# A two-layer encoder kernel: RWKV mask products, zero-state products, halves of widening products, mLSTM heads and the residual, reordered

**Trace summary.** One profiled execution on the slowest core, in us unless ns is written; L12 is line 12 of the kernel. 1 busy time (PEld: TensorE's weight loads), 2 busy tenths in 40 slices (PEclk: granted clock), 3 DMA queues, 4 the chain that ended last, 5 costly groups with the idle time before them and its releaser, 6 DMA issues.

```text
span 1826.1 us, 64816 instructions
## 1 busy us (share of the span) xinstructions
PE 1730.9 (95%) x29342; PEld 1520.0 (83%) x29342; DVE 728.3 (40%) x1818; ACT 367.9 (20%) x858; POOL 2.9 (0%) x12
## 2 busy tenths in 40 slices
PE   7999988999999999998898999999999999989997
PEld 6887877577777788787667999999999999989986
DVE  6976746211020397674525232222322232222324
ACT  5443412011000554341203000000000000000001
POOL 0000000000000000000000000000000000000000
PEclk9999999999999999999999999999999999999999
DMA  8323212524344332322185999999999999999995
GB/s 316 118 97 116 93 49 79 220 104 162 148 146 152 139 116 103 110 92 69 49 322 218 420 426 426 426 426 426 426 426 426 426 424 415 400 369 418 426 426 214
DMA packets 55111, 473.28 MB, mean 259 GB/s; under 512 B 5280, under 2 KB 5568, under 8 KB 20960
## 3 DMA queue, kind: packets, MB, share of 16 engines
q1 hardware_dynamic: 53456, 463.49, 63.2%
q10 hardware_dynamic: 1184, 5.75, 0.9%
q0 software_dynamic: 368, 2.64, 0.3%
HBM read 470.80 MB, written 1.06 MB: 258 GB/s over the span
## 4 chain that ended last, share of the span: by engine, by line
PE 76%; DMA 16%; DVE 3%; issue 3%; ACT 2%; SPq 0%; DVEq 0%; ACTq 0%
PE bank L1103 17%; DMA ring<-in_moe 15%; PE bank L875 11%; PE bank L1023 9%; PE bank L539 9%; PE bank L925 8%; PE bank L945 4%; PE bank L907 3%; PE bank L889 3%; PE bank L1050 2%; PE bank L702 1%; PE bank L1093 1%; PE bank L679 1%; PE bank L689 1%; PE bank L784 1%
## 5 line engine op out<-in xcount | busy, mean ns | idle before, releaser
L1103 PE MATMUL bank<-arena,ring 128*64 128x80 f32 (+2 forms) x8192 | 307.0, 233 | 20.2 <-DMA ring<-in_moe 12.4
L1103 PEld LDWEIGHTS bank<-arena,ring 128*64 128x64 f32 x8192 | 291.4, 137 | 27.7 <-issue 14.2
L2079 DVE TENSOR_TENSOR arena<-arena,bank 128x80 f32<-128x80 f32 (+2 forms) x224 | 52.9, 236 | 515.4 <-ACT arena L1394 515.4
L1394 ACT ACTIVATE arena<-bank 128x80 f32<-128x80 f32 (+3 forms) x246 | 61.4, 250 | 893.9 <-PE bank L1103 705.5
L875 PE MATMUL bank<-xT,ring 128*128 128x256 f32 x1024 | 227.7, 381 | 0.0
L1103 PE MATMUL bank<-arena 128*64 128x80 f32 (+2 forms) x6144 | 223.3, 232 | 1.2 <-DVE arena L2121 0.6
L875 PEld LDWEIGHTS bank<-xT,ring 128*128 128x128 f32 x1024 | 192.9, 190 | 30.6 <-issue 5.0
L1103 PEld LDWEIGHTS bank<-arena 128*64 128x64 f32 x6144 | 214.9, 137 | 3.7 <-issue 1.1
L1023 PE MATMUL bank<-arena,ring 128*64 128x80 f32 (+2 forms) x4096 | 163.1, 232 | 2.5 <-issue 2.5
L539 PE MATMUL bank<-xT,ring 128*128 128x256 f32 x704 | 156.9, 384 | 8.0 <-DMA ring<-in_w_in 8.0
L1023 PEld LDWEIGHTS bank<-arena,ring 128*64 128x64 f32 x4096 | 153.1, 137 | 7.4 <-issue 3.3
(11 more groups left out here) (414 smaller groups left out, 1509.0 us busy)
## 6 DMA issues: line engine op xcount, KB each, us to landing
ring<-in_moe SPq DMA_DIRECT2D x128, 1536.0 KB, 16.7
arena<-in_moe SPq DMA_DIRECT2D x96, 1536.0 KB, 15.8
ring<-in_ffn SPq DMA_DIRECT2D x22, 1536.0 KB, 6.5
ring<-in_w_gate SPq DMA_DIRECT2D x32, 1024.0 KB, 4.9
ring<-in_w_in SPq DMA_DIRECT2D x14, 1536.0 KB, 6.4
ring<-in_w_branch SPq DMA_DIRECT2D x8, 1024.0 KB, 4.8
ring<-in_w_out SPq DMA_DIRECT2D x8, 1024.0 KB, 5.9
arena<-ml_rows ACTq DMA_DIRECT2D x4, 512.0 KB, 4.6
```

The source lines that it names most:

```text
L1103: last = mm(bank[c:c + STRIP, g * CAP:g * CAP + n], w[:, at:at + STRIP], rhs[:, kt, 0:n], start=(kt == 0), stop=(kt == KT - 1), skip_group ...
L1394: f(ff_sl[:, i % 2, 0:n], bank[:, 0:n], ACT.Silu).then_inc(S["h_silu"], 1)
L2079: tt_(ACTIVE_H[:, i, 0:PLACES[e]], ff_sl[:, s % 2, 0:PLACES[e]], bank[:, CAP:CAP + PLACES[e]], ALU.mult)\
```

**Starting point.**

- time, median of 3 runs: 1824.56 us (1823.58 to 1826.01)
- the profiled execution, its own time: 1827.94 us
- its span: 1826.1 us
- PE busy: 1730.9 us (95%)
- DVE busy: 728.3 us (40%)
- ACT busy: 367.9 us (20%)
- chain that ended last: PE 76%, DMA 16%, DVE 3%, issue 3%, ACT 2%
- L702 waits put down to issue, to ACT L1302: 2.4 us, 1.0 us
- L754 waits for ACT L1345, L518 waits for DVE L1906: 2.2 us, 1.8 us
- one matmul group of a gate (L875, 32 matmuls): 7.07 to 7.27 us
- a quarter of a widening product (L889, 8 matmuls): 1.89 to 1.99 us, undisturbed
- mLSTM `weights(0)` (L1854) and `exponents(1)` (L1846) on DVE, layer 1: 1.23 us and 1.67 us
- RWKV masks to the end of mLSTM's reads: 178.51 to 317.2 us (layer 0), 776.66 to 914.6 us (layer 1)

**Computes.**

```python
p = x @ w_in[l] + b_in[l]
branches = (attention_mixer(...), rwkv7_mixer(...), s5_mixer(...), mlstm_mixer(...))
merged = jnp.zeros_like(x)
for n in range(N_BRANCH):
    merged = merged + jax.nn.sigmoid(x @ w_gate[l, n] + b_gate[l, n]) * (branches[n] @ w_branch[l, n])
x = layer_norm(ALPHA * x + merged @ w_out[l], ln1_g[l], ln1_b[l])
...
x = layer_norm(ALPHA * x + ff, ln2_g[l], ln2_b[l])

# RWKV, one step of one direction, the state starts at zero
sa = jnp.einsum('bhvk,bhk->bhv', state, -kk_t)
state = state * w_t[:, :, None, :] + sa[..., None] * kka_t[:, :, None, :] + v_t[..., None] * k_t[:, :, None, :]
y_t = jnp.einsum('bhvk,bhk->bhv', state, r_t)
```

**Patch.**

- RWKV: gate (0, 3)'s first half goes ahead of the wait for the features and the mask products, in bank 6; its second half stays behind them. On VectorE the level blocks of the next level are made ahead of the current level's update instead of after it.
- RWKV recurrence: at step 0 the state is zero, so its products with it are left out, and z is made before level 5's products and copied by ScalarE there. `branch(L, 0, (s,))` is split: one half into the step's wait, the other behind the step. The mean's subtraction is one instruction instead of two, and goes ahead of the last `products(L, 0, ...)`.
- mLSTM: VectorE does `rwkv_out` ahead of `weights(0)` and `exponents(1)`; TensorE does `branch(L, 1, (h,))` ahead of `reads(h)` for all h, and gate (3, 1) to (3, 3) follow reads 1 to 3.
- Merge: the residual's products go ahead of mLSTM's widening product, which gets banks 6 and 7; the output projection waits for each quarter of the merged sum instead of for all four.

```diff
@@ -309,7 +309,7 @@
         rw_S2 = area(4352, 2, 4, HD)
-        rw_Z, rw_U, rw_T = area(4864, 4, HD), area(5120, 4, HD), area(5376, 4, HD)
+        rw_Z, rw_U, rw_T = area(9472, 4, HD), area(5120, 4, HD), area(5376, 4, HD)
         rw_Y = area(8448, 2, T)
@@ -641,6 +641,7 @@
                 gate(L, 0, 2)
+                gate(L, 0, 3, (0,), bank=6)
                 pe.wait_ge(S["rw_feat"], L + 1)
@@ -652,7 +653,27 @@
                             if ch == NCH - 1:
-                                fill(last)
+                                fill(last, ("rwM", L, dp, k))
+
+                lanes = lambda s: [(dp, (s if dp < 2 else NCH - 1 - s), h) for dp in range(4) for h in (0, 64)]
+
+                def parts(*works):
+
+                    for at in range(0, 8, 2):
+                        for b, s, lhs, rhs, start, stop in works:
+                            for dp, ch, h in lanes(s)[at:at + 2]:
+                                last = mm(b[h:h + 64, dp * 64:(dp + 1) * 64], lhs(dp, ch, h), rhs(dp, ch, h),
+                                          start=start and dp == 0, stop=stop, skip_group_check=True)
+                    return last
+
...
 
@@ -664,11 +685,14 @@
                     if lev in FILL_GATES:
-                        gate(L, *FILL_GATES[lev])
+                        gate(L, *FILL_GATES[lev], *(() if lev else ((1,),)))
                     if lev == ROWS_LEVEL + 1:
                         ml_rows(L)
                     if lev == 0:
                         continue
+                    if lev == 5:
+                        z = open_bank(("rwZ", L, 0), "rw_Z")
+                        fill(parts((z, 0, MM(2), V, True, True)), ("rwZ", L, 0))
                     for d in range(2):
@@ -690,39 +714,24 @@
                 pe.wait_ge(S["rw_tok"], 8 * (L + 1))
-                pe.wait_ge(S["rw_XT"], 12 * (L + 1))
-
...
-
-                z, y = open_bank(("rwZ", L, 0), "rw_Z"), open_bank(("rwY", L, 0), "rw_Y")
-                inc(parts((z, 0, MM(2), V, True, False), (y, 0, V, MM(3), True, False)), "rw_from_V")
-                pe.wait_ge(S["rw_from_V"], L + 1)
+                y = open_bank(("rwY", L, 0), "rw_Y")
+                y_now = [(y, 0, V, MM(3), True, False)]
                 for s in range(NCH):
                     more = s < NCH - 1
                     state, U = lane(rw_S2[:, s % 2, :, :]), lane(rw_U)
                     if more:
                         b = open_bank(("rwS", L, s), "dve_freed", bank=6 + s % 2)
-                    pe.wait_ge(S["rw_S"], NCH * L + s + 1)
-                    k_state = [(b, s, Kt, V, True, False)] if more else []
-                    fill(parts(*k_state, (z, s, AR(0), state, False, True)), ("rwZ", L, s))
+                        k_state = [(b, s, Kt, V, True, False)]
+                    else:
+                        k_state = []
+                    if s:
+                        pe.wait_ge(S["rw_S"], NCH * L + s + 1)
+                        fill(parts(*k_state, (z, s, AR(0), state, False, True)), ("rwZ", L, s))
+                        branch(L, 0, (s,), (0,))
+                    else:
+                        parts(*k_state)
+                        parts(*y_now)
+                        pe.wait_ge(S["rw_XT"], 12 * (L + 1))
                     u = open_bank(("rwU", L, s), "rw_U")
@@ -730,21 +739,24 @@
                     fill(parts(*z_next, (u, s, XT, lane(rw_Z), True, True)), ("rwU", L, s))
-                    parts((y, s, state, AR(1), False, False))
+                    if s:
+                        parts((y, s, state, AR(1), False, False))
                     here, y_next = (y, s, U, MM(1), False, True), []
                     if more:
                         y = open_bank(("rwY", L, s + 1), "rw_Y")
                         y_next = [(y, s + 1, V, MM(3), True, False)]
+                    if not s:
+                        branch(L, 0, (s,), (0,))
                     pe.wait_ge(S["rw_U"], NCH * L + s + 1)
                     if more:
                         fill(parts((b, s, Bt, U, False, True)), ("rwS", L, s))
                     fill(parts(*y_next, here), ("rwY", L, s))
-                    branch(L, 0, (s,))
+                    branch(L, 0, (s,), (1,))
 
             def rwkv_mean(L):
 
                 pe.wait_ge(S["rw_Y"], NCH * (L + 1))
-                b = open_bank(("rwmu", L), "dve_freed")
+                b = open_bank(("rwmu", L), "rw_yc")
                 fill(mm(b[:, :], C("mean64"), rw_Y.rearrange("p a b -> p (a b)"), start=True, stop=True))
@@ -823,12 +835,11 @@
                     both = [open_bank(("mlS", L, 2 * j + i), "ml_S") for i in range(2)]
-                    for st in range(2):
-                        for i, o in enumerate((0, 64)):
+                    for i, o in enumerate((0, 64)):
+                        for st in range(2):
                             last = mm(two(both[i])[:, st, :], ml_qk[o:o + 64, 2 + j, st * P:(st + 1) * P],
                                       ml_qk[o:o + 64, j, :], start=True, stop=True)
-                            if st:
-                                fill(last)
+                        fill(last)
 
@@ -848,16 +859,12 @@
                 for h in range(4):
-                    if h == 0:
-                        reads(h)
                     branch(L, 1, (h,))
-                    if h:
-                        reads(h)
+                    reads(h)
                     if h == 0:
                         scores(1)
-                    if h < 2:
-                        gate(L, 3, h + 1)
-                gate(L, 3, 3)
+                    else:
+                        gate(L, 3, h)
                 pe.wait_ge(S["ml_h"], 4 * (L + 1))
@@ -866,39 +873,49 @@
 
-            def gate(L, br, k):
-
-                w = unit_wait(pe, ("gate", L, br, k))
-                b = open_bank(("gate", L, br, k), "mg_gate")
-                for q in range(2):
+            def gate(L, br, k, halves=(0, 1), bank=None):
+
+                name = ("gate", L, br, k)
+                if 0 in halves:
+                    unit_wait(pe, name)
+                    open_bank(name, "mg_gate", bank=bank)
+                w, b = stream[units[name]][2], banks[job_at[name]]
+                for q in halves:
                     for kt in range(KT):
                         last = mm(two(b)[:, q, :], w[:, q, kt * P:(kt + 1) * P], xT[:, kt, :],
                                   start=(kt == 0), stop=(kt == KT - 1))
-                fill(last)
-                unit_ends(("gate", L, br, k), "bank_filled")
-
-            def branch(L, br, quarters):
+                if 1 in halves:
+                    fill(last, name)
+                    unit_ends(name, "bank_filled")
+
+            def branch(L, br, quarters, halves=(0, 1), bank=None):
 
                 w = unit_wait(pe, ("branch", L, br))
                 done, n = BRANCH_DONE[br]
                 pe.wait_ge(S[done], n * (L + 1))
                 for k in quarters:
-                    b = open_bank(("br", L, br, k), "mg_sum")
-                    for q in range(2):
+                    if 0 in halves:
+                        open_bank(("br", L, br, k), "mg_sum", bank=bank)
+                    b = banks[job_at["br", L, br, k]]
+                    for q in halves:
                         for ct in range(2):
                             last = mm(two(b)[:, q, :], w[:, ct, (2 * k + q) * P:(2 * k + q + 1) * P],
                                       brT[:, br, ct, :], start=(ct == 0), stop=(ct == 1))
-                    fill(last, ("br", L, br, k))
-                unit_ends(("branch", L, br), "bank_filled")
+                    if 1 in halves:
+                        fill(last, ("br", L, br, k))
+                if 1 in halves:
+                    unit_ends(("branch", L, br), "bank_filled")
+
+            def out_residual(L):
+                align(2 * 4)
+                for k in range(4):
+                    residual(open_bank(("out", L, k), "ln_z"), k // 2, k % 2, True)
 
             def out_projection(L):
-                align(2 * 4)
-                b = [open_bank(("out", L, k), "ln_z") for k in range(4)]
-                for k in range(4):
-                    residual(b[k], k // 2, k % 2, True)
-                pe.wait_ge(S["mg_done"], 4 * (L + 1))
+                b = [banks[job_at["out", L, k]] for k in range(4)]
                 for u in range(4):
                     w = unit_wait(pe, ("out", L, u))
+                    pe.wait_ge(S["mg_done"], 4 * L + u + 1)
                     order = [(c, k) for c in range(2) for k in range(4)]
@@ -1112,7 +1129,11 @@
                 mlstm(L)
-                branch(L, 3, range(4))
+                out_residual(L)
+                for k in range(4):
+                    if k >= 2:
+                        pe.wait_ge(S["mg_sum"], sums_done(L, 3, k - 2))
+                    branch(L, 3, (k,), bank=6 + k % 2)
                 out_projection(L)
@@ -1292,12 +1313,16 @@
                             continue
```

(39 more changed lines are left out.)

**Forecast.** Both mixer stages were taken as bound by TensorE, with short waits for VectorE or ScalarE. Waits of 32.6 us plus about 4 us of clock, less 5 us of new waits, net 31 to 32 us: 1793 us, range 1785 to 1807.

**Outcome.** The edit saved 1.7% of the run time.

| | before | after |
|---|---|---|
| time, median (range) | 1825.28 us (1823.58 to 1828.69, 4 runs) | 1795.09 us (1792.70 to 1798.03, 4 runs) |
| the profiled execution, its own time and its span | 1827.94 us, 1826.1 us | 1794.48 us, 1792.7 us |
| PE busy | 1730.9 us (95%) | 1720.6 us (96%) |
| matmul instructions | 29342 | 29278 |

The ratio is 0.9833, with a 95% interval of 0.9812 to 0.9854: 30 us faster, 27 to 34 us by the interval. The two profiled spans lie 33.4 us apart.

A forecast was written before the change was run, and what follows sets the result against it.

The forecast's parts named there:

- Which resource: Both mixer stages: TensorE bounds them, running almost without a break, with short waits for VectorE or ScalarE.
- The waits themselves: Both layers' mixers: TensorE's waits filled with work of other branches, 32.6 us in sum.
- The wait for the RWKV features: Ahead of the mask products: 5.6 us over both layers, to go whole behind a 7 us gate put in front.
- The waits before the widening products: Mixers, both layers: of 8.0 us, 7.5 go; RWKV output leaves 2.9 us of mLSTM work, residual covers last mLSTM step.
- the doubling levels: Of 8.3 us of waits before them, about 6.5 should go, as level blocks no longer stand behind the transpose.
- the recurrence: 5.0 us of waits for ScalarE and 3.4 us beside them, covered by half a widening product; 6.5 us taken.
- New waits: Allowance of 5 us: first two mLSTM reads 4 us apart instead of 13.6, half a gate less behind the masks.
- The clock: Low clock after two of the waits: filling the waits should give back about 4 us over both layers.
- No matrix product is removed: Mixer stages: the change was said to remove no matrix product and only take away waits.
- The sum: 32.6 us of waits, about 4 us of clock, 5 us allowed for new waits: net 31 to 32 us.
- The expert stage: Full on the DMA side, but later loads wait for TensorE's progress, so an earlier start moves the end as much.
- The slower side: Mixers lose 0.08 of the clock, 26 us; reads' short distance and pinned banks cost 10: about 1829 us; slower 0.03.

**Why the prediction was right.**

The forecast was 1793 us, 31 to 32 us less than before; measured were 1795.09 against 1825.28 us, 30 us less. The main cause is that work of other branches and a better order on VectorE take away short waits of TensorE in the two mixer stages (31.7 us of waits gone, 7.8 us new), and that with the waits the stretches at a low clock behind them are gone (8.6 us; over the mixers the granted clock rose from 0.96 to 1.00). Putting back four parts of the reordering together (the old mLSTM order, the whole gate (0,3) behind the mask products, VectorE's level blocks behind each update, attention's widening products whole) brought the kernel to 1820.43 us, 25 of the 30 us. The mechanism was forecast; several of its terms were off. Term by term:

- **Which resource.** That the mixers are bound by TensorE, with short waits for VectorE and ScalarE, held. The stages that do not belong to the mixers kept their length: the expert stage took 848.5 us before and 848.85 us after.
- **The waits themselves** were counted as 32.6 us; in the profile about 31.7 us of them went. The wait for the RWKV features went whole (5.6 of 5.6 us), though what stands in front of the mask products is half a gate of 3.5 us and not the 7 us gate that the forecast named. The waits before the widening products went too (8.0, forecast 7.5), and so did the wait before the last of the four mLSTM reads (3.5; the forecast calls it the last but one) and 3.2 us of variance and residual (forecast 3). Ahead of the doubling levels 6.2 us went (forecast 6.5), in the recurrence 5.2 us of 8.4 (forecast 6.5). The last is short by 1.3 us: 2.5 us of pauses for which the profile names no cause stand in the recurrence, one of 1.35 us in layer 0 and one of 1.18 us in layer 1. The waits for ScalarE's copies did go, from 6.0 to 0.7 us. With attention's widening products put whole behind the recurrence's steps again they came back (5.6 us), and the kernel took 1798.00 us, 2.9 us more; in its profiled execution 1.5 us of the difference are one gate in layer 0 that ran at a low clock, which the edit does not explain.
- **New waits** were allowed 5 us, since the first two mLSTM reads stand closer together and half a gate less stands behind the masks. They are 7.8 us: 2.7 us at the second read, 4.8 us at gate (1,1), which stands behind level 1, and 0.3 us for a copy. The 4.8 us are the mis-sized part. The missing half gate made TensorE come early there: with the whole gate behind the masks this wait is gone. And something that the forecast booked only as a gain made VectorE come late: it makes level 2's blocks ahead of the update that frees that gate's bank. With these blocks alone put back behind the update the wait fell from 2.4 to 0.95 us a layer; the kernel took 1791.70 us, which is within the spread of the times. The forecast's "4 us apart instead of 13.6" for the first two reads also took the old distance too short: their starts lay 17.6 and 18.8 us apart, 14.5 and 15.7 us without the wait of 3.1 us between them.
- **The clock** was put at 4 us; the groups of the kernel before that were granted less than full clock cost 8.6 us. They are the mask products in layer 1 (1.6 us), three groups of level products in layer 0 (2.8 us), the first widening product in both layers (2.3 us) and the scores behind it (1.9 us): each is its duration less that of the same group at full clock. None of them ran slow after. This is the other mis-sized term, and it was read from two rows where the timeline had more. With the whole gate (0,3) alone put back behind the mask products the weight of the clock shows: the profiled execution had 0.8 us more of waits net and 3.3 us more in the mask products (5.39 instead of 3.75 us in both layers), and the median was 1799.09 us, 4.0 us more.
- **"No matrix product is removed"** was wrong: leaving out the products with the zero state takes 64 matmul instructions, at 0.69 us for 32 in the timeline 1.4 us. This and the clock's 8.6 us are 10.0 us that TensorE should be busy less; its busy time fell by 10.3 us.
- **The sum**: 31.7 us of waits, less 7.8 us, plus 8.6 us and 1.4 us, is 33.9 us, against 33.4 us between the two profiled spans. The forecast had 32.6, less 5, plus 4. The misses in new waits, in the clock and in the removed products nearly cancel, so the time was met better than its parts.
- **The expert stage** was said to start earlier and end as much earlier though its DMA is full. Its start moved by 33.75 us and the end by 33.4 us.
- **The slower side** named a low clock over the filled stretches. The opposite came: the granted clock over the profiled execution rose from 0.99 to 0.996, and over the mixers from 0.96 to 1.00.

The largest single part is the mLSTM order. With it alone put back the kernel took 1804.73 us, 9.6 us more; the wait before RWKV's first widening product was again 3.04 us in each layer, although the other change ahead of that product, the subtraction of RWKV's mean in one instruction instead of two, was kept. That run put the old order back on three engines at once, but the traces tie this wait to VectorE's: in layer 1 of the kernel before VectorE's RWKV output ended at 884.07 us and the product started at 884.17, and with the order put back the times were 860.87 and 860.98. The forecast's reason, 2.9 us of mLSTM work ahead of the output, is only part of it. In the old order VectorE also stood still for 3.27 us ahead of that work, waiting for ScalarE's exponential. With the output in front of it, that wait of VectorE is put to use.

The Trainium skill, "TensorE: Matmul & The Clock Gate", Part 1, What's actually happening, gives the clock gate two levels, 1.2 and 2.4 GHz. The trace agrees: before the change the first widening product of layer 1 and the scores behind it were granted 0.50 of full speed, and took twice as long or nearly so (3.75 and 2.08 us against 1.89 and 1.14).

**What to carry to other kernels.**

Price a wait of a busy TensorE with the groups behind it: hold each against the same group elsewhere in the timeline, all of them and not two, and add what the low clock costs. When an engine's order is changed, look not only for the wait that it shortens but for every bank and buffer that its delayed instruction frees; here work moved ahead of the updates took 5.6 us of waits away at levels 4 and 5 and made 2.9 us at level 2. Moved at the later levels only, it kept the first without the second by the waits, though the times are too close to tell. A filler taken from one gap leaves the next one open: half a gate of 3.5 us covered 2.8 us in front of the masks and cost up to 2.4 us behind them.

**What the runs showed that was not expected.**

- The low clock behind a wait comes and goes for the same wait. Behind 2.80 us ahead of the mask products they took 5.39 us in layer 1 and 3.75 us in layer 0 before, and 5.39 us in both layers with the gate behind the masks. Behind 3.04 us, with the old mLSTM order put back, the first widening product took 3.64 us in layer 1 and 1.97 us in layer 0. Behind 2.4 us gate (1,1) took 8.60 us once, in one layer of the run with the widening products whole, and 7.14 us in the kernel after. Behind 1.28 us, in layer 0 before, 64 level products took 3.01 us, and 2.08 us in layer 1 and in both layers with the level blocks put back.
- In the recurrence of the kernel after TensorE paused once in each layer for 1.35 and 1.18 us in the midst of a group of equal products, with no releaser in the profile; in layer 1:

```profile
827.93 0.44 PE L665 MATMUL bank<-arena 64*64 64x64 f32 x11
829.56 0.57 PE L665 MATMUL bank<-arena 64*64 64x64 f32 x21 [1.18 <-issue]
```

VectorE had finished the state that this group reads by then (its two instructions started at 827.05 and took 0.49 us). Pauses of this kind are not tied to the halves of the widening products: the kernel before has one of 0.58 us, at 253.30 us, and two kernels with halves have none in layer 0. What all twelve of them in the recurrences of the eight traces share is the traffic of the DMA: each ended 2.1 to 2.5 us after a packet of an instruction queue had moved. In the kernel after these are the packets at 827.1 us and, in layer 0, at 243.9 us, against pauses that ended at 829.56 and 246.41. Other such packets went by without a pause (at 831.6 us, for one). That TensorE had run out of instructions and waited for that packet fits these times, but no run tried it.
